# Two of the four mixes of each pair of MLP activation tiles moved from VectorE to GpSimd

### What does this kernel compute?

```python
def _mlp(h, w1, w2):
    a = jax.nn.relu(jnp.einsum('btd,df->btf', h, w1))
    return jnp.einsum('btf,fd->btd', a * a, w2)
...
x = x + _mlp(_rmsnorm(x, lw['norm_mlp_g']), lw['mlp_w1'], lw['mlp_w2'])
```

### Which lines change?

GpSimd makes T3 and T4, with the same two subtractions on the same tiles and into the same places; VectorE keeps T1 and T2. A second semaphore counts T3 and T4, and what waited for all four mixes now waits for both semaphores. VectorE's and ScalarE's remaining instructions keep their order.

```diff
@@ -2828,7 +2828,7 @@
     READS = {S4: 1, S2: 2, A12: 3, S3: 4, S1: 6, A22: 7}
     MOVING = {A11: B11, S4: B22, S2: T2, A12: B21, S3: T3, S1: T1, A22: T4}
     PER = UP + NOP * PAIRS
-    relu_made, sq_made, t_made = k.sem("mp_relu"), k.sem("mp_sq"), k.sem("mp_t")
+    relu_made, sq_made, t_made, t34_made = k.sem("mp_relu"), k.sem("mp_sq"), k.sem("mp_t"), k.sem("mp_t34")
     b_hi, b_lo = [k.sem(f"mp_bhi{i}") for i in range(4)], [k.sem(f"mp_blo{i}") for i in range(4)]
     s_made, p1_made = k.sem("mp_s"), k.sem("mp_p1")
     read, x11_sum, x12_sum, x21_sum, x22_sum = (k.sem("mp_" + n) for n in ("read", "x11", "x12", "x21", "x22"))
@@ -2989,7 +2989,8 @@
             act.wait_ge(dn.multiplied, up_seq(g, i) + 1)
             if i >= 3:
                 n = PAIRS * g + (i - 3) // 2
-                act.wait_ge(t_made, 4 * n + (4 if i % 2 == 0 else 3))
+                act.wait_ge(t_made, 2 * n + (2 if i % 2 == 0 else 1))
+                act.wait_ge(t34_made, 2 * n + (2 if i % 2 == 0 else 1))
                 act.wait_ge(b_lo[int(i % 2 == 0)], n + 1)
             elif g and i < 2:
                 act.wait_ge(b_lo[3], PAIRS * g)
@@ -3007,10 +3008,10 @@
                 act.wait_ge(sq_made, 2 * n + 2)
                 out, src = plain[0][0][:, B21:B22 + 1, pair, :], halves(s[1])
             elif which == 2:
-                act.wait_ge(t_made, 4 * n + 2)
+                act.wait_ge(t_made, 2 * n + 2)
                 out, src = mixed[0][:, 0, pair, :], tmix[:, 0, :]
             else:
-                act.wait_ge(t_made, 4 * n + 4)
+                act.wait_ge(t34_made, 2 * n + 2)
                 out, src = mixed[0][:, 1:4, pair, :], tmix[:, 1:4, :]
             nc.scalar.copy(out, src).then_inc(b_hi[which], 1)
 
@@ -3094,27 +3095,24 @@
             n = PAIRS * g + pair
             s = [sq[:, (2 * pair + m) % 3, :] for m in range(2)]
             b11, b12, b21, b22 = s[0][:, 0:HALF], s[0][:, HALF:T], s[1][:, 0:HALF], s[1][:, HALF:T]
-            t2, t1, t3, t4 = (tmix[:, i, :] for i in range(4))
+            t2, t1 = (tmix[:, i, :] for i in range(2))
             if which == T1:
                 dve.wait_ge(sq_made, 2 * n + 1)
                 if n:
                     dve.wait_ge(b_lo[3], n)
                 ins = tt(t1, b12, b11, ALU.subtract)
-            elif which == T2:
+            else:
                 dve.wait_ge(sq_made, 2 * n + 2)
-                dve.wait_ge(t_made, 4 * n + 1)
+                dve.wait_ge(t_made, 2 * n + 1)
                 ins = tt(t2, b22, t1, ALU.subtract)
-            elif which == T3:
-                ins = tt(t3, b22, b12, ALU.subtract)
-            else:
-                dve.wait_ge(t_made, 4 * n + 2)
-                ins = tt(t4, b21, t2, ALU.subtract)
             ins.then_inc(t_made, 1)
 
         def lo_hidden(g, pair, which):
             n = PAIRS * g + pair
             s = [sq[:, (2 * pair + m) % 3, :] for m in range(2)]
             dve.wait_ge(b_hi[which], n + 1)
+            if which == 3:
+                dve.wait_ge(t34_made, 2 * n + 2)
             at = {0: lambda p: plain[p][0][:, B11, pair, :], 1: lambda p: plain[p][0][:, B21:B22 + 1, pair, :],
                   2: lambda p: mixed[p][:, 0, pair, :], 3: lambda p: mixed[p][:, 1:4, pair, :]}[which]
             src = {0: s[0][:, 0:HALF], 1: halves(s[1]), 2: tmix[:, 0, :], 3: tmix[:, 1:4, :]}[which]
@@ -3194,8 +3192,7 @@
                     mix_hidden(g, i // 2, T1)
                     lo_hidden(g, i // 2, 0)
                 else:
-                    for t in (T2, T3, T4):
-                        mix_hidden(g, i // 2, t)
+                    mix_hidden(g, i // 2, T2)
                     lo_hidden(g, i // 2, 1)
                     lo_hidden(g, i // 2, 2)
                     if i == UP - 1:
@@ -3209,7 +3206,21 @@
         finish(NG - 1, PAIRS - 1)
         add_square(k, dve, KD - 1, xsq, xsquared, xadded)
 
-    return sync, tensor, scalar, vector
+    def gpsimd(pool):
+        for n in range(NG * PAIRS):
+            s = [sq[:, (2 * (n % PAIRS) + m) % 3, :] for m in range(2)]
+            b12, b21, b22 = s[0][:, HALF:T], s[1][:, 0:HALF], s[1][:, HALF:T]
+            t2, _, t3, t4 = (tmix[:, i, :] for i in range(4))
+            pool.wait_ge(sq_made, 2 * n + 2)
+            if n:
+                pool.wait_ge(b_lo[3], n)
+            nc.gpsimd.tensor_tensor(t3, b22, b12, ALU.subtract).then_inc(t34_made, 1)
+            pool.wait_ge(t34_made, 2 * n + 1)
+            pool.wait_ge(t_made, 2 * n + 2)
+            nc.gpsimd.tensor_tensor(t4, b21, t2, ALU.subtract).then_inc(t34_made, 1)
+            pool.wait_ge(t34_made, 2 * n + 2)
+
+    return sync, tensor, scalar, vector, gpsimd
 
 
 def gla_to_mlp(k, gl, mg, wo, mp):
@@ -3221,7 +3232,7 @@
     with nc.Block() as block:
         m_sync, m_tensor, m_scalar, m_vector, m_gpsimd = merge(k, mg, wo, wide)
         out = OutNorm(k, mg, wo, mp, wide)
-        p_sync, p_tensor, p_scalar, p_vector = mlp(k, mp, out, wide)
+        p_sync, p_tensor, p_scalar, p_vector, p_gpsimd = mlp(k, mp, out, wide)
 
         @block.sync
         def _(sp):
@@ -3255,6 +3266,7 @@
         def _(pool):
             g_gpsimd(pool)
             m_gpsimd(pool)
+            p_gpsimd(pool)
 
 
 def final_norm(k):
```

### What did one profiled run look like?

How to read it: one execution, slowest core, us unless ns; L and a number is a source line. 1 busy time by engine, 2 the same in 40 slices (tenths; PEclk the granted TensorE clock), 3 DMA queues, 4 the chain that set the end, 5 groups by cost and what they waited for, 6 DMA issues and landing times. The chain is left out here.

```text
span 1999.8 us, 38535 instructions
## 1 busy us (share of the span) xinstructions
PE 1908.1 (95%) x15309; PEld 1376.0 (69%) x15309; DVE 1152.9 (58%) x2171; ACT 755.8 (38%) x1286; POOL 214.6 (11%) x415
## 2 busy tenths in 40 slices
PE   6899988899999989999999999999999999999997
PEld 5786655577777765666667666666886786687686
DVE  5340144567888855552416545675855774674586
ACT  5332212356666633623322333243323323322341
POOL 2300032333222100010021210000000000000000
PEclk9999999999999999999999999999999999999999
DMA  8712354412111031031120673111121121122112
GB/s 229 196 53 70 131 179 131 129 54 66 45 35 33 24 87 37 22 105 47 31 81 14 186 234 102 32 33 53 43 64 54 33 74 43 33 64 64 43 43 98
DMA packets 200046, 154.67 MB, mean 77 GB/s; under 512 B 10337, under 2 KB 185606, under 8 KB 199818
## 3 DMA queue, kind: packets, MB, share of 16 engines
q1 hardware_dynamic: 190090, 137.43, 23.4%
q0 software_dynamic: 4416, 10.57, 1.9%
q10 hardware_dynamic: 5376, 4.39, 0.7%
HBM read 125.18 MB, written 31.33 MB: 78 GB/s over the span
## 5 line engine op out<-in xcount | busy, mean ns | idle before, releaser
L227 PE MATMUL ps<-hH,wH 128*128 128x352 f16 x816 | 166.6, 313 | 4.1 <-DVE wL L177 2.6
L299 PE MATMUL ps<-hH,wH 128*128 128x352 f16 x480 | 151.6, 316 | 16.0 <-ACT cmpT L311 13.1
L227 PE MATMUL ps<-hH,wL 128*128 128x352 f16 x816 | 166.8, 313 | 0.0
L227 PE MATMUL ps<-hL,wH 128*128 128x352 f16 x816 | 166.8, 313 | 0.0
L2928 PE MATMUL ps<-arena,wH 128*128 128x264 f16 x1024 | 157.1, 276 | 1.5 <-DVE wL L3070 1.5
L299 PE MATMUL ps<-hL,wH 128*128 128x352 f16 x480 | 151.3, 315 | 0.0
L299 PE MATMUL ps<-hH,wL 128*128 128x352 f16 x480 | 151.3, 315 | 0.0
L2907 PE MATMUL ps<-hH,wH 128*128 128x352 f16 x720 | 146.6, 313 | 1.7 <-DVE wL L3064 1.7
L2907 PE MATMUL ps<-hL,wH 128*128 128x352 f16 x720 | 146.6, 313 | 0.0
L2907 PE MATMUL ps<-hH,wL 128*128 128x352 f16 x720 | 146.6, 313 | 0.0
L206 DVE SCALAR_TENSOR_TENSOR wL<-w,wH 128x1024 f16<-128x1024 f32 x28 | 34.5, 1233 | 184.6 <-ACT wH L199 184.6
(11 more groups left out here) (479 smaller groups left out, 4128.6 us busy)
## 6 DMA issues: line engine op xcount, KB each, us to landing
w<-in_mlp_w SPq DMA_DIRECT2D x64, 512.0 KB, 4.2
w<-in_w_in SPq DMA_DIRECT2D x36, 512.0 KB, 5.0
hH<-gates SPq DMA_DIRECT2D x24, 528.0 KB, 4.0
gates<-cmpT SPq DMA_DIRECT2D x20, 528.0 KB, 3.0
paw<-in_w_in SPq DMA_DIRECT2D x13, 512.0 KB, 4.8
hL<-in_w_branch SPq DMA_DIRECT2D x24, 256.0 KB, 4.3
arena<-xTd SPq DMA_DIRECT2D x8, 528.0 KB, 7.1
fxn<-in_x_prompt SPq DMA_DIRECT2D x8, 512.0 KB, 5.2
```

Of the source, the lines that this page charges most:

```text
L227: ins = nc.tensor.matmul(k.ps[:, 3 * parity + c, 0:CH], w[:, kt, :], x[:, kt, c * CH:(c + 1) * CH], start=(kt == 0 and x is inH and w is w ...
L299: ins = k.nc.tensor.matmul(k.ps[:, self.bank, 0:CH], w[:, i % 2, kt, :], x[:, kt, c * CH:(c + 1) * CH], start=(m == 0), stop=(m == 3 * KD ...
```

### How long did it take before?

| | before |
|---|---|
| time, median of 3 runs | 2007.1 us |
| time of the profiled execution | 2001.43 us |
| its span | 1999.8 us |
| PE busy | 1908.1 us (95%) |
| DVE busy | 1152.9 us (58%) |
| ACT busy | 755.8 us (38%) |
| POOL busy | 214.6 us (11%), none of it behind 1339 us |
| mean granted clock | 0.987 |

### What was expected?

TensorE was taken to set the stage's time. Twelve stops of about 0.4 us (4.8 us) plus 4 us at group ends made 8.8 us, lowered to 7.4 for uncertain turns: 2014.5 us, range 2008 to 2020, slower given 0.75.

### Faster or slower?

The edit cost 1.1% of the run time.

Four runs of the changed kernel took 2016.88, 2041.16, 2022.10 and 2037.61 us, median 2029.86 us, against 2007.21 us (2004.84 to 2007.99, four runs) before: ratio 1.0112, 95% interval 1.0071 to 1.0153. The change makes the kernel slower. Six further runs of it, made later beside 24 runs of the kernel before, gave 2019.14 against 2006.56 us, ratio 1.0066 (1.0041 to 1.0091). The two runs near 2040 us had a mean granted clock of 0.971 and 0.972, the others 0.981 to 0.985. Span times mean clock, the time that would be left at full clock, is 1979.0 to 1984.0 us in all four (each good to 1 us): what makes those two longer is, in size, a lower clock and not longer waits, and in which stage it was lower is in none of the traces.

The account below looks back on a forecast made before the run.

Parts of the forecast that it names:

- That the two engines exclude each other: Earlier in the trace, a VectorE operation of 1.25 us takes 3.24 us beside GpSimd; so no working alongside was expected.
- The layout of one pair: One pair's mixes and lower halves in turn: weight split ends near 1518.3 instead of 1516.3, TensorE wants it at 1517.9.
- About 1 us more at each group end: At the four group ends the same delay holds up the third and fourth products' splits by about 1 us: 4 us.
- the sum of 8.8 us: Twelve TensorE stops of about 0.4 us where the next tile starts, 4.8 us, plus 4 us at four group ends.
- the uncertain order of turns: Order in which VectorE and GpSimd alternate; its uncertainty was the reason to take 7.4 us instead of 8.8.
- The strongest other side: GpSimd's two mixes fall into VectorE's gaps, 0.9 us waits vanish, time 2004 us; faster by over 0.2% given 0.04.
- the 0.9 us waits: TensorE's four waits for VectorE, 0.9 us each; would mostly go if GpSimd worked alongside, which was not expected.

### Why the direction was right and the size too small

The forecast was 2014.5 us (2008 to 2020), 7.4 us more than before. The first four runs of the change had a median of 2029.86 us, 22.7 us more; the profiled one of them, of 2016.88 us, has a span 15.4 us longer.

**The main cause.** GpSimd and VectorE do not work next to each other on these instructions; they take turns. Taking T3 and T4 (turns of 0.6 us each) off VectorE put two GpSimd instructions of 1.17 us each into the same sequence, 1.1 us more, and T4's turn now comes behind the lower half of the blocks, so that VectorE is idle for another 1.0 us until ScalarE has cast T4. So the last lower half of a pair starts 2.1 us later (7.03 us behind the start of the squaring instead of 4.95). Its 1.6 us of slack before TensorE needs the next weights is used up. TensorE stops at eleven up tiles, 6.4 us, and 3.9 us longer at the four group ends; behind three of these its granted clock falls to half, 5.1 us. Together that is the 15.4 us of the profiled run. With GpSimd making mere copies at the same moments, which nothing reads, the kernel took 2027.26 us; with the delay made by VectorE itself and GpSimd idle it took 2019.95 us, like six runs of the change on that chip, 2019.14 us; and with GpSimd making as many subtractions behind the first block of a pair, where VectorE has time, it took 2009.63 us against 2007.95 us, no difference resolved (2.4 us faster to 9.2 us slower); of the stops in its trace one alone is longer, by 1.0 us.

**That the two engines exclude each other** was right. The forecast read it from an instruction of VectorE that takes 1.25 us alone and 3.24 us beside GpSimd elsewhere in the trace, and the changed kernel shows it in the pair itself: the 1056-column lower half takes 1.89 us instead of 1.25, and ends 1.11 us behind T3. The Trainium skill, page "SBUF — State Buffer", section "SBUF: two separate sides", calls the port pair that the two share an exclusive lock, held for the whole instruction, and names as a holder also a VectorE operation with two SBUF inputs, against a GpSimd operation that reads SBUF; the trace agrees, at 0.6 us a turn on VectorE and 1.17 us on GpSimd.

**The layout of one pair,** turn by turn up to a stop of 0.4 us at twelve up tiles, 4.8 us, was right to a tenth: 0.41 us is recorded. Count and price were off. There are eleven such stops, not twelve: behind the first pair of the first group there is none. And a stop costs 0.58 us by the distance of the tiles (11.32 us over a stop, 10.74 without), since the recorded times of matmuls overlap and the idle time shows too little. So 4.8 us became 6.4 us.

**About 1 us more at each group end, for late weights of the third and fourth product, 4 us in all,** was right in size (0.98 us) and partly right in place: the third product waits 1.48 us for its weights instead of 0.37, and the second 0.73 instead of 0.86 us. The split of the third's weights stands behind the lower half of T2, which had waited for GpSimd's T4.

**The step that failed** was to end the sum at the stops. It had no term for TensorE's clock, and so took it to stay at 1.00, as in this stage before. In place of nothing the profiled run shows 5.1 us: behind stops of 0.73 and 1.48 us the clock stood at half, 1.7 us lost each time, at three of four group ends. In the profile of the change at the last pair of a group only, it fell at one of the four; in that of the change at the other pairs only, whose new stops are of 0.41 us, at none. The median of the first four runs lies further out than this term, through two runs whose excess is a lower clock too, by its size; whether the change makes that part is not shown (see what stays open). The Trainium skill, page "TensorE: Matmul & The Clock Gate", section "Part 1: The HAM clock gate", says that the clock goes by how busy TensorE has recently been; the stretches here agree, though not each stop brings one.

**Taking the sum of 8.8 us down to 7.4** for the uncertain order of turns was wrong: the turns fell as laid out, and the stops alone made 10.3 us.

**The strongest other side,** that GpSimd's mixes fall into VectorE's gaps, the 0.9 us waits at the group ends vanish and the time is 2004 us, had a grain of truth: these waits fell from 0.86 to 0.73 us. The mixes did not fit the gaps.

**What stays open.** The range ended at 2020 us; six later runs of the change had a median of 2019.14 us, the first four 2029.86 us. That the six came out inside the range is its width and not its sum, which lacked the clock. Two of the first four took 2037.61 and 2041.16 us with a clock of 0.972 and 0.971, and of neither is there a trace. A run of 2033.51 us at 0.974 came with GpSimd idle in the stage and late lower halves, one of 2026.37 us at 0.972 with GpSimd working where VectorE has time, and one of 2020.40 us at 0.976 among 24 of the kernel before. So long runs with a low clock are not the change's alone; whether it makes them more frequent is not shown. Their excess is the clock's, by its size: span times mean clock is 1979.0 and 1980.4 us in the two, 1980.9 to 1985.5 us in the other eight runs of the change, and 1969.8 to 1976.0 us in those 24 before. By this measure, too, the change's stops cost about 10 us; the rest of the loss, and most of the spread, is clock.

### What carries over to other kernels?

Work moved from VectorE to GpSimd is not work in parallel where both read and write SBUF: lay out their instructions in turn, with GpSimd's time (here 1.17 us against 0.6), and look for the first consumer whose slack is less than the delay. As many GpSimd subtractions added no stop where VectorE had time to lose behind them, but for one at the head of the stage. When a stage runs at full clock, price new stops of the matrix engine by the distance of its matmuls and add a term for the clock behind the longer ones. Where times spread, compare span times mean clock as well: it tells a lower clock from longer waits.

### What did the runs show of the hardware?

Three things were not expected. GpSimd got its turn at the end of VectorE's running instruction when it had been waiting, and VectorE the same: in the pair shown, T2 on VectorE (to 1514.15 us), T3 on GpSimd (to 1515.33), the lower half of the blocks (to 1516.44), T4 on GpSimd (to 1517.60) and the lower half of T2 (to 1518.16) alternate. Where both had work to start, T4, begun at 1515.40, came ahead of the lower half of T2, begun at 1516.36; that GpSimd has precedence, and not the one that came first, is not shown. Four equal pairs of stops (0.73 and 1.48 us) halved the clock three times in one run of the changed kernel and twice in another, for a loss of 1.7 us each; behind the first group end of the kernel in which GpSimd made mere copies 3.4 us were lost. And the kernel before itself spreads over 2001.19 to 2020.40 us in 24 runs on one chip, with a mean clock from 0.988 down to 0.976, which is more than the three runs at the start had shown.
